# Gates and branch projections computed with tokens in the output rows

**Profile.** How to read it: one execution, slowest core, us unless ns; L and a number is a source line. 1 busy time by engine, 2 the same in 40 slices (tenths; PEclk the granted TensorE clock), 3 DMA queues, 4 the chain that set the end, 5 groups by cost and what they waited for, 6 DMA issues and landing times.

```text
span 1555.2 us, 22300 instructions
## 1 busy us (share of the span) xinstructions
PE 1502.0 (97%) x8692; PEld 1303.7 (84%) x8692; DVE 1103.8 (71%) x970; ACT 916.1 (59%) x848; POOL 68.9 (4%) x101
## 2 busy tenths in 40 slices
PE   7999999899998999999899999999999999999995
PEld 7889999899998889999778787887878878787884
DVE  5546466444445646565678898888888889888886
ACT  5544444433333653535377777777777777777773
POOL 4000000200000100000010000000000000000200
PEclk9999999899999999999999999999999999999998
DMA  7544343755526444442897998989989899998991
GB/s 319 190 148 150 136 163 126 308 202 179 186 81 244 164 152 146 137 162 66 327 347 308 369 422 340 396 345 379 423 317 413 343 383 383 350 420 345 369 423 64
DMA packets 60733, 417.02 MB, mean 268 GB/s; under 512 B 7248, under 2 KB 7344, under 8 KB 12416
## 3 DMA queue, kind: packets, MB, share of 16 engines
q1 hardware_dynamic: 54864, 397.43, 65.7%
q0 software_dynamic: 5808, 18.73, 3.1%
HBM read 405.06 MB, written 11.01 MB: 268 GB/s over the span
## 4 chain that ended last, share of the span: by engine, by line
PE 95%; DVE 2%; issue 1%; ACT 1%; DMA 1%; POOL 0%; POOLq 0%; DVEq 0%; ACTq 0%
PE ps L1474 30%; PE ps L1476 29%; PE ps L1475 29%; PE ps L1805 1%; PE ps L1577 1%; PE ps L1602 1%; PE ps L1578 1%; DMA merged<-in_gain 1%; DVE hn L940 0%; PE ps L1588 0%; PE ps L1812 0%; POOL rstd L493 0%; DVE xs_lo L1269 0%; DVE w_lo L1241 0%; ACT w_hi L801 0%
## 5 line engine op out<-in xcount | busy, mean ns | idle before, releaser
L1241 DVE TENSOR_TENSOR w_lo<-raw,w_hi 128x2048 fp32r<-128x2048 f32 x261 | 598.2, 2292 | 94.7 <-ACT w_hi L801 88.9
L801 ACT CAST w_hi<-raw 128x2048 fp32r<-128x2048 f32 x260 | 497.9, 1915 | 197.6 <-PE ps L1476 197.6
L1474 PE MATMUL ps<-act_hi,w_hi 128*128 128x256 f32 x1120 | 321.5, 287 | 1.5 <-DVE act_lo L948 1.5
L1475 PE MATMUL ps<-act_lo,w_hi 128*128 128x256 f32 x1120 | 319.1, 285 | 0.0
L1476 PE MATMUL ps<-act_hi,w_lo 128*128 128x256 f32 x1120 | 319.0, 285 | 0.0
L1474 PE MATMUL ps<-w_hi,xs_hi 128*128 128x512 f32 x708 | 284.6, 402 | 11.1 <-DVE xs_lo L1269 8.0
L957 DVE TENSOR_TENSOR w_lo<-raw,w_hi 128x2048 fp32r<-128x2048 f32 x80 | 182.7, 2290 | 145.3 <-ACT w_hi L613 145.2
L1476 PE MATMUL ps<-w_hi,xs_lo 128*128 128x512 f32 x708 | 277.1, 391 | 0.0
L1475 PE MATMUL ps<-w_lo,xs_hi 128*128 128x512 f32 x708 | 276.4, 390 | 0.0
L613 ACT CAST w_hi<-raw 128x2048 fp32r<-128x2048 f32 x80 | 152.3, 1908 | 165.6 <-PE ps L1476 162.8
L1474 PEld LDWEIGHTS ps<-act_hi,w_hi 128*128 128x128 f32 x1120 | 217.1, 194 | 5.3 <-issue 2.6
(11 more groups left out here) (312 smaller groups left out, 1697.1 us busy)
## 6 DMA issues: line engine op xcount, KB each, us to landing
raw<-in_moe_gu SPq DMA_DIRECT2D x174, 1024.0 KB, 9.2
raw<-in_moe_w SPq DMA_DIRECT2D x88, 1024.0 KB, 9.0
raw<-in_mix_w SPq DMA_DIRECT2D x80, 1024.0 KB, 4.9
raw<-in_dense_gu SPq DMA_DIRECT2D x22, 1024.0 KB, 4.9
raw<-in_dense_w SPq DMA_DIRECT2D x11, 1024.0 KB, 4.9
x_rows<-zeros POOLq DMA_DIRECT2D x8, 512.0 KB, 9.1
xtok<-x_rows POOLq DMA_DIRECT2D x7, 512.0 KB, 8.1
y_rows<-yrow POOLq DMA_DIRECT2D x7, 512.0 KB, 8.9
```

The source lines that it names most:

```text
L801: act.copy(w_hi[:, slot, :], src).then_inc(e_hi[t], 1)
L1241: dve.tensor_tensor(w_lo[:, slot, :], raw[:, 3 * t + fs, :] if src is None else src, f32(w_hi[:, slot, :]), ALU.subtract).then_inc(e_lo[t], 1)
L1474: pe.matmul(o, a_hi, b_hi, start=start, stop=False, skip_group_check=True)
L1475: pe.matmul(o, a_hi, b_lo, start=False, stop=False, skip_group_check=True)
```

**Starting point.**

- median of 3 runs: 1553.32 us (1553.14 to 1556.81)
- profiled execution, its own time: 1556.84 us
- its span in the trace: 1555.2 us
- PE, DVE, ACT busy: 97%, 71%, 59% of the span
- mean granted clock of TensorE: 0.989 of full speed
- chain of waits that ended last: PE 95% of the span, DVE 2%
- PE's waits for DVE in the mixer and dense stages (0 to 560 us): 20.0 us, all at a norm (18.5 and 1.5)
- matmul, 128x256 moving / 128x512 moving, duration: 285 to 287 ns / 390 to 402 ns
- transpose of 128x128 (GLA output), duration: 273 ns
- 128x1024 sigmoids of a gate panel, ACT: four of 128x256, 1.57 us together

**Task.**

```python
def hybrid_mixer(h, w_in, b_f, conv_w, w_a2, b_a, g_gla, w_pa, w_pb, w_pc, w_gate, b_gate, w_o):
    proj = h @ w_in
    ...
    o_a = fox_attention(...)      # 256 x 512
    o_b = short_gated_conv(b_u, b_bg, b_cg, conv_w)
    o_c = gla_chunked(...)
    g_a, g_b, g_c = jnp.split(jax.nn.sigmoid(h @ w_gate + b_gate), N_BRANCHES, axis=-1)
    merged = g_a * (o_a @ w_pa) + g_b * (o_b @ w_pb) + g_c * (o_c @ w_pc)
    return merged @ w_o
```

**Change tried.** The gates and branch projections get the other form: activations are loaded as the stationary operand, 512 weight columns move, and tokens are in the rows. The gate's bias is then along the columns: it is loaded as a tile of 128 x 512, added by VectorE, and ScalarE's sigmoid follows in place. The merged sum has tokens in the rows, and TensorE transposes each half into PSUM, from where it is split. The first half is transposed ahead of proj21, the second inside out0. The parameter list and a few semaphores change to suit.

```diff
         for br in (1, 0, 2):
             for half in range(2):
-                rows.append((f"gate{br}{half}", True, KD, "act", "act"))
-                rows.append((f"proj{br}{half}", True, WB // P, "o%d" % br, "dve"))
+                rows.append((f"gate{br}{half}", False, KD, "act", "dve"))
+                rows.append((f"proj{br}{half}", False, WB // P, "o%d" % br, "dve"))
         for half in range(2):
             rows.append((f"out{half}", False, KD, "merged", "dve"))
...
-        gate_s = hn[:, 0, :].rearrange("p (a t) -> p a t", t=S)
-        prod_s = hn[:, 1, :].rearrange("p (a t) -> p a t", t=S)
+        gate_s = hn[:, 0, :].rearrange("p (t n) -> p t n", n=UC)
+        gbias = hn[:, 1, :].rearrange("p (j n) -> p j n", n=UC)
+        merged_tok = merged[:, :, :].rearrange("p a t -> p (a t)").rearrange("p (t n) -> p t n", n=D)
...
                         pool.dma_start(f_key[2 + i:99 + i:32, j, :], f_parts[4 * j:4 * j + 4, 2 + i, :]).then_inc(s_frow[j], 16)
+                pool.wait_ge(g_in, l + 1)
+                for i in range(NG - 1):
+                    if i >= 2:
+                        pool.wait_ge(evac_dve, evacuated(l * NPAN + NAMES.index(GATES[i - 2]), "dve"))
+                    pool.dma_start(gbias[:, i % 2, :], gate_b[l, i]).then_inc(gb_loaded[i % 2], 16)
                 pool.wait_ge(g_ms, l + 1)
                 pool.tensor_tensor(ors[:, :], oss[:, :], mhalf[:, 0:2 * HC], ALU.pow).then_inc(g_rstd, 1)
+                pool.wait_ge(evac_dve, evacuated(l * NPAN + NAMES.index(GATES[NG - 3]), "dve"))
+                pool.dma_start(gbias[:, (NG - 1) % 2, :], gate_b[l, NG - 1]).then_inc(gb_loaded[(NG - 1) % 2], 16)
                 inverse_root(2 * l + 1)
...
                     name = NAMES[p]
                     bank = ((G0 + p) % 2) * 2
+                    if name.startswith("gate"):
+                        act.wait_ge(evac_dve, evacuated(G0 + p, "dve"))
+                        act.activation(gate_s, gate_s, ACT.Sigmoid).then_inc(gt_sig, 1)
+                        return
                     if EVAC[p] != "act":
                         return
...
-                    else:
-                        br, half = int(name[4]), int(name[5])
-                        if NAMES[p] == "gate10":
-                            act.wait_ge(g_in, l + 1)
-                        else:
-                            act.wait_ge(evac_dve, evacuated(G0 + p - 1, "dve"))
-                        for c in range(4):
-                            col = R_BG + l * 3 * KD + br * KD + half * 4 + c
-                            ins = act.activation(gate_s[:, c, :], src[:, c * S:(c + 1) * S], ACT.Sigmoid,
-                                                 bias=prm[:, col:col + 1])
-                        ins.then_inc(evac_act, 1)
...
                     if NAMES[p] in ("proj20", "proj21"):
                         half = int(NAMES[p][5])
-                        act.wait_ge(mg_sum, 2 * l + half + 1)
-                        act.copy(merged_hi[half], merged[:, 4 * half:4 * half + 4, :]).then_inc(mg_hi, 1)
+                        act.wait_ge(mg_T, 2 * l + half + 1)
+                        act.copy(merged_hi[half], banks(BX + 2 * half, 2).rearrange("p (a t) -> p a t", t=S)).then_inc(mg_hi, 1)
...
                     elif name.startswith("proj"):
                         half = int(name[5])
-                        dve.wait_ge(evac_act, evacuated(G0 + p - 1, "act"))
-                        mh = merged[:, half * 4:half * 4 + 4, :].rearrange("p a t -> p (a t)")
-                        gs = gate_s.rearrange("p a t -> p (a t)")
+                        i = GATES.index(NAMES[p - 1])
+                        dve.wait_ge(gt_sig, NG * l + i + 1)
+                        s3 = src.rearrange("p (t n) -> p t n", n=UC)
+                        cols = slice(half * UC, (half + 1) * UC)
                         if name[4] == "1":
-                            dve.tensor_tensor(mh, gs, src, ALU.mult).then_inc(evac_dve, 1)
+                            ins = dve.tensor_tensor(merged_tok[:, :, cols], gate_s, s3, ALU.mult)
+                            link(ins)
+                            dve.sem_inc(evac_dve, 1)
                         else:
-                            pr = prod_s.rearrange("p a t -> p (a t)")
-                            link(dve.tensor_tensor(pr, gs, src, ALU.mult))
+                            link(dve.tensor_tensor(gate_s, gate_s, s3, ALU.mult))
                             dve.sem_inc(evac_dve, 1)
-                            ins = dve.tensor_tensor(mh, mh, pr, ALU.add)
-                            link(ins)
+                            link(dve.tensor_tensor(merged_tok[:, :, cols], merged_tok[:, :, cols], gate_s, ALU.add))
+                    elif name.startswith("gate"):
+                        i = GATES.index(name)
+                        if i == 0:
+                            dve.wait_ge(g_in, l + 1)
+                        dve.wait_ge(gb_loaded[i % 2], 16 * (NG // 2 * l + i // 2 + 1))
+                        dve.tensor_tensor(gate_s, src.rearrange("p (t n) -> p t n", n=UC),
+                                          gbias[:, i % 2:i % 2 + 1, :].to_broadcast([P, TT, UC]), ALU.add).then_inc(evac_dve, 1)
...
                         half = int(NAMES[p][5])
                         dve.sem_inc(mg_sum, 1)
                         dve.wait_ge(mg_hi, 2 * l + half + 1)
-                        dve.tensor_tensor(merged_lo[half], merged[:, 4 * half:4 * half + 4, :], f32(merged_hi[half]),
-                                          ALU.subtract).then_inc(mg_out, 1)
+                        dve.tensor_tensor(merged_lo[half], banks(BX + 2 * half, 2).rearrange("p (a t) -> p a t", t=S),
+                                          f32(merged_hi[half]), ALU.subtract).then_inc(mg_out, 1)
...
+                def merged_transpose(half):
+                    pe.wait_ge(mg_sum, 2 * l + half + 1)
+                    for k in range(4):
+                        for t in range(TT):
+                            c = (4 * half + k) * P
+                            ins = pe.transpose(banks(BX + 2 * half, 2)[:, k * S + t * P:k * S + (t + 1) * P],
+                                               merged_tok[:, t, c:c + P], ident[:, :])
+                    ins.then_inc(mg_T, 1)
...
                                 w = slice(kk * UC, (kk + 1) * UC)
                                 tok = slice(c * P, (c + 1) * P)
+                                if name == "out0" and j == 0 and c == 1 and kk == 0:
+                                    merged_transpose(1)
                                 ins = mm3(ps[:, b0 + c, :], hi[:, ko, tok], lo[:, ko, tok],
                                           w_hi[:, u % SRING, w], w_lo[:, u % SRING, w], k == 0, last)
...
                     if NAMES[p] == "gate20":
                         gla_transpose()
+                    if NAMES[p] == "proj21":
+                        merged_transpose(0)
                     panel(p)
```

More of the change, by code:

```diff
@@ L20, with hybrid_trunk @@
 OFFS = [sum(SIZES[:i]) for i in range(len(SIZES))]
-def hybrid_trunk(nc, x, gain, mix_w, small_w, params, b_f, w_a2, dense_gu, dense_w2, router_w, moe_gu, moe_w2, out):
+def hybrid_trunk(nc, x, gain, mix_w, gate_b, small_w, params, b_f, w_a2, dense_gu, dense_w2, router_w, moe_gu, moe_w2, out):
     F32, F32R, BF16, I32 = mybir.dt.float32, mybir.dt.float32r, mybir.dt.bfloat16, mybir.dt.int32
@@ L68, in hybrid_trunk @@
     NPAN = len(panels_of(0))
+    GATES = [r[0] for r in panels_of(0) if r[0].startswith("gate")]
+    NG = len(GATES)
     NUNIT = sum(r[2] // KW for r in panels_of(0))
@@ L130, in hybrid_trunk @@
         iota_i = keep[:, 0:P].bitcast(I32)
-        NCONV, NBA, NGG, NBG = L * 3 * WB // P, L * WK // P, L * WB // P, L * 3 * D // P
-        R_CONV, R_BA, R_GG, R_BG = 0, NCONV, NCONV + NBA, NCONV + NBA + NGG
-        NPRM = R_BG + NBG
+        NCONV, NBA, NGG = L * 3 * WB // P, L * WK // P, L * WB // P
+        R_CONV, R_BA, R_GG = 0, NCONV, NCONV + NBA
+        NPRM = R_GG + NGG
         mix = ExitStack()
@@ L259, in hybrid_trunk @@
         x_loaded = [sem(f"x_loaded{t}") for t in range(TT)]
-        prm_loaded, bf_loaded = sem("prm_loaded"), sem("bf_loaded")
-        wsm_loaded, wa2_loaded, wr_loaded = sem("wsm_loaded"), sem("wa2_loaded"), sem("wr_loaded")
+        small_loaded = sem("small_loaded")
+        wsm_loaded, wa2_loaded = sem("wsm_loaded"), sem("wa2_loaded")
         gain_loaded, out_stored = sem("gain_loaded"), sem("out_stored")
@@ L270, in hybrid_trunk @@
         evac_act, evac_dve = sem("evac_act"), sem("evac_dve")
-        s_zero, s_split, s_done, s_biased = sem("s_zero"), sem("s_split"), sem("s_done"), sem("s_biased")
+        zeroed, s_split, s_done, s_biased = sem("zeroed"), sem("s_split"), sem("s_done"), sem("s_biased")
         s_aTc, s_ln, s_rows, s_fone = sem("s_aTc"), sem("s_ln"), sem("s_rows"), sem("s_fone")
@@ L289, in hybrid_trunk @@
         g_on, g_oT, g_ohi, g_out = sem("g_on"), sem("g_oT"), sem("g_ohi"), sem("g_out")
```

(35 more changed lines are left out.)

**After the run.** The edit cost 0.56% of the run time.

The changed kernel takes 1563.2 us (median of 5 runs, 1562.88 to 1565.41). The kernel before took 1554.64 us in the 5 runs beside them (1553.14 to 1556.81). The ratio is 1.0056, with a 95% interval of 1.0041 to 1.0071: 8.6 us slower. The profiled execution took 1563.34 us, its span is 1561.8 us.

What follows compares the result with a forecast made beforehand. TensorE was taken to bound the kernel where the change acts: 1553.3 - 6.5 + 4.5 + 2 x (5.4 + 3 + 0.3) = 1568.7, plus 1 to 2 us for the clock; predicted 1570 us, range 1561 to 1578.

Steps and rivals of the forecast that it cites:

- its direction: Whole kernel: the change makes it slower, chance 0.90, against 0.06 for the same and 0.04 for faster.
- this wait: From gate21's end, ahead of proj21: ScalarE's copy and split, then VectorE's split, keep TensorE idle 5.4 us a layer.
- a unit of weights saves 0.18 us: Gates and branch projections: 5.58 against 5.76 us a unit; eighteen units a layer, two layers, remove 6.5 us.
- the 0.3 us of the forecast: Before proj20: the normalised GLA output already arrives with no slack, which costs 0.3 us a layer.
- 4.5 us for 32: Added transposes of the merged sum: some 4.5 us of TensorE work if they start 0.14 us apart, an estimate.
- the second wait: In out0: VectorE's queue slips, so the second half is summed about 3 us after TensorE wants to turn it.
- the clock behind the gaps: After TensorE's idle gaps: the granted clock may dip, for another 1 to 2 us beyond the summed 1568.7.

**Why the prediction was right in its direction and too high.**

**The main cause.** The kernel got 8.6 us slower (ratio 1.0056) because ScalarE and VectorE now stop at the first half of the merged sum until TensorE has transposed it, and TensorE does so only behind the last gate panel (gate21). Both engines work in the order of their programs, and the split of the weights of the next panel (proj21, the last branch projection) stands behind that stop. TensorE was idle for 5.3 us ahead of proj21 in each layer. With only the order changed, so that the weights are split first, the kernel took 1550.2 us, 3.5 us below the kernel before; with only this stop put into the kernel before (no transposes, no new form), it took 1569.2 us against 1553.7. The prediction named this wait and sized it at 5.4 us.

**The new form of matmul.** The prediction said that the durations (0.285 against 0.39 us) mislead, and that by the distance of the starts a unit of weights saves 0.18 us, 6.5 us in all. The sign and order of size held: the stretch from gate10 to gate21 became 3.77 and 3.75 us shorter in the two layers, 7.5 us. The single number was off, since the distance was read at the dense stage's down projection (0.2325 us); the gate panels run at 0.2275 (gate01, of two units, went from 11.50 to 10.92 us, 0.29 a unit), branch projections at some 0.2325 (proj01, of one unit, from 5.70 to 5.58, so 0.12). The wait for the normalised GLA output ahead of proj20 grew from 0.23 to 0.56 us a layer, as the 0.3 us of the forecast had it. The Trainium skill, in "TensorE: Matmul & The Clock Gate", section "Back-to-back issue gap", gives 512/2.4 + 2.5 = 216 ns for isolated matmuls and some 131 ns for a sustained stream with weight loads. The trace shows 227.5 to 232.5 ns for such a stream, so the measurement decides: 131 ns would have promised a gain that is not there.

**The transposes.** The forecast was 4.5 us for 32. Eight took 0.79 to 0.87 us from their first start to that of the matmul behind them at full clock, so the 32 took 3.2 to 3.5 us.

**The step that failed: the second wait and the clock were added up.** The second half of the merged sum is transposed inside out0, the first output panel. The prediction put 3 us a layer for this half's sum coming late, and another 1 to 2 us in all for the clock behind the gaps, as separate terms: 7 to 8 us. The changed kernel's trace has an idle time of only 0.53 and 0.9 us ahead of the second transposes, and proj21 longer by 1.85 and 1.46 us, at a granted clock of 0.5 (1.2 GHz) at first: 4.7 us for both in the two layers. They overlap. TensorE, slower in proj21, arrives later at a sum that VectorE finishes at its own time. With the first gap filled by matmuls on constants, proj21 took 5.67 us at full clock, the wait for the sum grew to 2.4 us, and the kernel was no faster (1564.8 us). So VectorE's queue sets the end of the pair, and the pair costs some 2.4 us a layer beside the 5.3 us (4.8 in both, against the 4.7 above): the prediction's 3 us was 0.6 too long, and its term for the clock behind this gap should not have been added.

**The sum.** With these sizes the two layers give +12.1 us, not +16.7. The rest, down to 8.6, lies in stages whose matmuls the change leaves alone, and the prediction had nothing on it. From the layers alone the time would be some 1565 to 1567 us (12.1 on top of 1553.3 or 1554.6), which also lies in its range.

Part of this rest goes with the form of the kernel. The end of the span, from TensorE's last group of matmuls, took 15.77 us in the kernel before and 15.89 with only the stop added; it took 14.36 or 14.37 in the three kernels of the new form. In the old form ScalarE starts the last norm 2.5 to 2.6 us after VectorE has ended its input, in the new form 0.1 us after. What holds it back is not shown.

The other part goes with the clock: the time of its return to 2.4 GHz behind the norms differs from one profiled execution to another. The first 192 matmuls of the dense stage took 25.35 us (granted clock 0.50 for the first 4.9 us) in the kernel before and 23.20 (1.00 from the first matmul) in the changed one, but 24.61 and 25.01 in its two variants (order changed, wait filled) and 25.03 in the kernel before with the stop. The first panel of layer 1 took 13.16 us in the kernel before and 11.58 to 11.60 in all others, the one with the stop among them. The Trainium skill, in "TensorE: Matmul & The Clock Gate", "Part 1: The HAM clock gate", says that one kernel shows different numbers of slow matmuls from run to run. The runs agree as far as their mean clock tells: over 11 executions of the kernel before it lay between 0.989 (1556.55 us) and 0.994 (1552.42 us). So some of this is chance: the slow first panel belongs to that one execution. Whether the rest owes anything to the change was not settled.

**What to carry to other kernels.**

When a step is given to another engine, look at where the engines that consume it stand in their own programs: an in-order engine that waits for the new step holds back everything written behind it, and here two moved blocks of code were worth 12 to 13 us. Read a pipelined engine's cost from the distance of starts, and in the very panel that changes, as another operand's pitch can differ by 2%. Two losses that end at the same wait are not added: take the later of the two. Where no such wait follows, as with the stop alone in the kernel before, each is paid in full.

**What the hardware showed that was not expected.**

- Matmuls of equal shape (128x512 moving, 128x128 stationary) start 0.2275 us apart where the stationary operand lies in the tiles act_hi and act_lo (24 in 5.45 us: the normalised activations, and the second half of the merged sum, which is kept there), and 0.2325 us apart where it lies in the tiles of the branch outputs or of the dense hidden rows (24 in 5.58, the first half of the merged sum among them). In these traces it goes with the tile, not with the data. With 256 columns moving the small difference has the other sign (0.1198 us from act_hi and act_lo, 96 in 11.50; 0.1188 from a branch output, 48 in 5.70). No run here explains it.
- Idle time of 5.3 us took the granted clock to 0.5 in both layers, and it was back at 1.00 within 5 us of work. With that time filled by matmuls on constants, a later wait of 2.4 us took the clock to 0.5 in layer 0 and not in layer 1 of the same execution.
- Ahead of the last norm, ScalarE stood idle for 7.02 and 7.15 us in the two kernels of the old form, and for 4.64 or 4.65 us in the three kernels of the new form, with the same work around it. No run here explains it.
